# A two-layer decoder trunk on one core: whole instead of halved remainders for the weights of the routed experts

## The edit

In `split_to` on VectorE, for units after U0 (those of the experts), nothing is issued at the first half of a unit; at the second half one operation of 2048 columns waits for ScalarE's second half (`hi_done`) and raises `lo_done`. `lo_half` is no longer raised there. In `unit` on TensorE the wait at such a unit's start is on `lo_done`, that is, for the whole remainder. The units of the stages ahead of the experts are left as they were. ScalarE goes on rounding in two halves, and its instructions, those of SyncE and those of GpSimd keep their order and waits.

```diff
@@ split_to on VectorE
                     s, r = (u - 1) % SPL, (u - 1) % RAW
-                    if at % 2:
+                    if u > U0:
+                        if at % 2 == 0:
+                            dve.wait_ge(hi_done, n.step("unit"))
+                            dve.tensor_tensor(w_lo[:, s, :], raw[:, r, :], w_hi[:, s, :].bitcast(F32),
+                                              ALU.subtract).then_inc(lo_done, 1)
+                    elif at % 2:
                         dve.wait_ge(hi_half, n.step("unit"))
@@ unit on TensorE
-                pe.wait_ge(lo_half, n.step("unit"))
+                in_experts = n.count["u"] > U0
+                pe.wait_ge(lo_done if in_experts else lo_half, n.step("unit"))
                 return s
```

## The computation

```
D_MODEL = 1024
D_FF = (7 * D_MODEL) // 2
N_EXPERTS = 8
...
    def expert_block(args):
        xb, e = args
        return (jax.nn.silu(xb @ w_gate[e]) * (xb @ w_up[e])) @ w_down[e]
...
    y = yb.reshape(P, D)[dest] * g_sorted[:, None].astype(t.dtype)
    out = jax.ops.segment_sum(y, tok_sorted, num_segments=N)
```

## Where the time went without the edit

| | |
|---|---|
| median of 3 runs | 1470.59 us |
| the profiled execution, its own time | 1470.37 us |
| its span in the profile | 1468.8 us |
| TensorE (PE) busy | 1411.0 us (96%) |
| VectorE (DVE) busy | 1215.0 us (83%) |
| ScalarE (ACT) busy | 1008.2 us (69%) |
| chain that ended last | PE 67%, DMA 11%, DVE 10%, ACT 3% |
| HBM | 438.37 MB read, 20.71 MB written, 313 GB/s over the span |

### Its profile

One profiled execution on the slowest core, in us unless ns is written; L12 is line 12 of the kernel. 1 busy time (PEld: TensorE's weight loads), 2 busy tenths in 40 slices (PEclk: granted clock), 3 DMA queues, 4 the chain that ended last, 5 costly groups with the idle time before them and its releaser, 6 DMA issues.

```text
span 1468.8 us, 18954 instructions
## 1 busy us (share of the span) xinstructions
PE 1411.0 (96%) x6739; PEld 1149.5 (78%) x6739; DVE 1215.0 (83%) x1504; ACT 1008.2 (69%) x1287; POOL 124.9 (9%) x175
## 2 busy tenths in 40 slices
PE   8999999999999999999999889999889999989997
PEld 6768888888988888888887678887668887667776
DVE  7775644554886689999999998999998999999897
ACT  7566444444524578877878887878887787888676
POOL 1000400000333084000000000000000000001000
PEclk9999999999999999999999999999999999999999
DMA  9515897554633569999999999999999999999993
GB/s 336 181 59 172 292 411 256 193 172 143 201 117 114 172 242 377 409 377 386 401 376 375 401 395 371 397 398 376 394 401 370 390 405 377 387 408 384 390 399 130
DMA packets 199230, 460.32 MB, mean 313 GB/s; under 512 B 9193, under 2 KB 18465, under 8 KB 199137
## 3 DMA queue, kind: packets, MB, share of 16 engines
q1 hardware_dynamic: 190240, 433.09, 80.2%
q0 software_dynamic: 7168, 25.43, 4.8%
q10 hardware_dynamic: 1728, 0.59, 0.2%
HBM read 438.37 MB, written 20.71 MB: 313 GB/s over the span
## 4 chain that ended last, share of the span: by engine, by line
PE 67%; DMA 11%; DVE 10%; ACT 3%; issue 2%; SPq 0%; DVEq 0%; ACTq 0%
PE bank L1696 20%; PE bank L1698 20%; PE bank L1697 20%; DMA raw<-in_w_gate_moe_dram 4%; DVE w_lo L1067 4%; DVE w_lo L1062 4%; DMA raw<-in_w_down_moe_dram 4%; DMA raw<-in_w_up_moe_dram 3%; ACT w_hi L673 2%; PE bank L1890 1%; PE bank L2061 1%; ACT w_hi L678 1%; PE bank L1702 1%; PE bank L1703 1%; PE bank L1717 0%
## 5 line engine op out<-in xcount | busy, mean ns | idle before, releaser
L673 ACT ACTIVATE w_hi<-raw 128x1024 fp32r<-128x1024 f32 x411 | 436.7, 1062 | 372.6 <-PE bank L1698 291.4
L1062 DVE TENSOR_TENSOR w_lo<-raw,w_hi 128x1024 fp32r<-128x1024 f32 x411 | 504.9, 1228 | 171.0 <-ACT w_hi L673 169.8
L1067 DVE TENSOR_TENSOR w_lo<-raw,w_hi 128x1024 fp32r<-128x1024 f32 x411 | 505.6, 1230 | 0.7 <-ACT w_hi L678 0.7
L1696 PE MATMUL bank<-w_hi,t_hi 128*128 128x512 f32 (+1 forms) x1144 | 450.1, 393 | 5.8 <-DVE w_lo L1062 4.3
L1697 PE MATMUL bank<-w_lo,t_hi 128*128 128x512 f32 (+1 forms) x1144 | 444.3, 388 | 0.0
L678 ACT ACTIVATE w_hi<-raw 128x1024 fp32r<-128x1024 f32 x411 | 430.1, 1046 | 0.9 <-DMA raw<-in_w_in_attn_dram 0.9
L1698 PE MATMUL bank<-w_hi,t_hi 128*128 128x512 f32 x728 | 284.0, 390 | 0.0
L1696 PEld LDWEIGHTS bank<-w_hi,t_hi 128*128 128x128 f32 x1144 | 215.2, 188 | 55.6 <-issue 6.9
L1697 PEld LDWEIGHTS bank<-w_lo,t_hi 128*128 128x128 f32 x1144 | 215.4, 188 | 43.6 <-issue 1.0
L1696 PE MATMUL bank<-w_hi,h_hi 128*128 128x512 f32 x408 | 163.7, 401 | 0.6 <-DVE h_lo L1291 0.5
L1698 PE MATMUL bank<-w_hi,t_lo 128*128 128x512 f32 (+1 forms) x416 | 160.4, 386 | 0.0
(11 more groups left out here) (329 smaller groups left out, 1253.9 us busy)
## 6 DMA issues: line engine op xcount, KB each, us to landing
raw<-in_w_gate_moe_dram SPq DMA_DIRECT2D x112, 1024.0 KB, 13.7
raw<-in_w_up_moe_dram SPq DMA_DIRECT2D x112, 1024.0 KB, 12.2
raw<-in_w_down_moe_dram SPq DMA_DIRECT2D x112, 1024.0 KB, 13.5
raw<-in_w_in_rec_dram SPq DMA_DIRECT2D x16, 1024.0 KB, 5.7
raw<-in_w_gate_dense_dram SPq DMA_DIRECT2D x14, 1024.0 KB, 5.4
raw<-in_w_up_dense_dram SPq DMA_DIRECT2D x14, 1024.0 KB, 6.8
raw<-in_w_down_dense_dram SPq DMA_DIRECT2D x14, 1024.0 KB, 4.9
raw<-in_w_in_attn_dram SPq DMA_DIRECT2D x8, 1024.0 KB, 14.9
```

The source lines that it names most:

```text
L673: act.activation(w_hi[:, (u - 1) % SPL, half], raw[:, r, half], ACT.Copy).then_inc(hi_half, 1)
L1062: dve.tensor_tensor(w_lo[:, s, half], raw[:, r, half], w_hi[:, s, half].bitcast(F32), ALU.subtract).then_inc(lo_half, 1)
L1067: dve.tensor_tensor(w_lo[:, s, half], raw[:, r, half], w_hi[:, s, half].bitcast(F32), ALU.subtract).then_inc(lo_done, 1)
L1696: pe.matmul(o, lh, rh, start=start, stop=False)
```

## Expected

No single engine bounds the kernel: TensorE paces full experts, loads the small experts' blocks, VectorE their down groups. Down groups 6.1, loads 2.5, filled hole -4.7 and additions 1.8 sum to +5.7 us: 1476.3 us, range 1471.0 to 1483.0.

## On the chip

New time over old: 1.0076, so slower.

The changed kernel takes 1481.61 us (median of 4 runs, 1480.86 to 1482.4); beside it, on the same chip, the kernel before took 1470.51 (4 runs, 1470.1 to 1470.79). The ratio is 1.0076, 95% interval 1.0058 to 1.0093: slower by 11.1 us. The forecast was 1476.3 us and slower, its range 1471.0 to 1483.0; so sign and range held, and the size was half of what came.

The account below looks back on a forecast made before the run.

Parts of the forecast that it names:

- Price of the operation: VectorE's whole remainder of 2048 columns lasts 2.30 us (bounds 2.14 and 2.46); about 23 us of busy time saved.
- Full experts, cost 0: In full experts the whole remainder comes later, but about 0.9 us of slack ahead of TensorE hides it: cost 0.
- Down groups, 6.26 us: Small experts' down groups: VectorE waits for ScalarE, period 6.26 against 5.26 us; with the hand-over +6.1 us per small expert.
- Last expert, -4.7 and +1.8: Last expert: a later start fills TensorE's idle hole, -4.7 us; additions to X delay three blocks by 0.6 each, +1.8.
- Loads that run dry, 2.5 us: Near the ends of the middle full experts, loads issued 7.0 us later leave DMA idle: 2.5 us, bounds 0 and 3.4.
- My 1.9 and 1.5: DMA standstill near the ends of the two middle full experts, 1.9 and 1.5 us, at most 3.4 together.
- Catching up: The next small expert regains lateness in its blocks, at 2.21 to 2.36 us a unit against 2.70, over 28 units.
- the last expert's first matmul 6 to 10 us later: Sign that the forecast is right: TensorE starts the last expert 6 to 10 us later than 1334.49.
- Swallowed: Rival: loads never run dry and the last expert's additions find slack; +1.4 us, 1472.0 us; chance 0.18.
- Faster: Rival: VectorE's operation counts and units rounded ahead cover the lost overlap; 3.6 us less, 1467.0 us; chance 0.10.
- The slack is gone: Rival: in full experts each whole unit is 0.1 us late for TensorE; 21 us, 1497 us in all; chance 0.05.
- The rule: Skill's advice, weighed without a size: group operations if the engine is saturated; break them up if an unsaturated engine causes bubbles.

Follow-up runs that it names:

- experiment 2: Whole remainders and whole waits only in the five full experts and each expert's first three units, otherwise the kernel before: 1472.88 us, ratio 1.0021.
- experiment 1: The kernel before with VectorE's halves kept; only TensorE waits for the whole remainder at each expert unit: 1470.33 us, ratio 1.0003.
- experiment 4: The change, but the 14 down units of each small expert in halves as before: 1473.47 us, ratio 1.0023.
- experiment 10: The kernel before with six raw buffers instead of seven: 1472.86 us, ratio 1.0018.
- experiment 7: The change, with a whole unit instead of none between sum and hidden remainder in small experts' down groups, on VectorE and ScalarE: 1498.07 us, ratio 1.0182.
- experiment 8: The kernel before, but small experts' down units and each expert's first three whole, with a whole unit between sum and hidden remainder: 1493.64 us, ratio 1.0164.
- experiment 9: The change, with ScalarE's rounding of the sum behind both halves of the next unit in small experts' down groups: 1473.46 us, ratio 1.0022.

## Review

### Why the prediction was right in sign and half in size

**Price of the operation**: 2.290 against 2.30. Right. The busy time that it saves was put at about 23 us (0.07 a unit) and came out at 17.6 (0.05 a unit); nothing in the sum hung on it.

**Full experts, cost 0**: they became 0.2 to 0.4 us longer each, and TensorE is busy throughout. Right to within that; the slack is not gone. It holds for the change, not everywhere: in experiment 2, where these experts start nearly in time, the two middle ones became 1.0 and 1.2 us longer, TensorE waiting 0.5 and 0.9 us for remainders, and the small ones behind them gave 1.0 of it back. Why the change escapes this I haven't traced.

**Down groups, 6.26 us**: each part is there. The next unit starts 0.94 after the hidden remainder (1101.14 to 1102.08), two units take 4.42 (to 1106.50), the sum 0.42, the rounding with its hand-overs 0.47: 6.25. The last small expert costs 13.5 - 7.4 = 6.1. Right. In the other two TensorE's first down unit is 1.6 and 4.9 late, its next expert 6.7 and 10.0: 5.1 each. There the kernel before had lost a part already. In each of these two experts one group of its own had a period of 6.42 and 6.32 instead of 5.26, and VectorE was idle in it behind ScalarE's first half, which waited for a `w_hi` buffer from TensorE:

```profile
848.04 0.42 DVE L1299 TENSOR_TENSOR work<-bank,work 128x256 f32<-128x256 f32 x1
849.52 1.22 DVE L1062 TENSOR_TENSOR w_lo<-raw,w_hi 128x1024 fp32r<-128x1024 f32 x1 [1.06 <-ACT w_hi L673]
```

```profile
848.43 1.06 ACT L673 ACTIVATE w_hi<-raw 128x1024 fp32r<-128x1024 f32 x1 [1.67 <-PE bank L1703]
```

TensorE had stood idle for 2.44 us ahead of that group, and its granted clock was 0.57 from 844.70 to 848.50, much of it the lower level of 1.2 GHz: its matmuls of 512 columns start 0.43 us apart there, at the upper level 0.23. In the third small expert the clock was 1.00 at this place, behind 2.51 us of idle time, and the period 5.26. Five of the kernels have the half unit there (the one before and experiments 1, 2, 4 and 10), which makes fifteen such groups in their profiles: the ten in which the first unit's matmuls start 0.37 to 0.43 apart took 5.9 to 6.6 us, the five with 0.23 took 5.25 or 5.26. So the loop through TensorE that experiments 7 and 8 closed throughout could close with half a unit too, for one group, where the clock was low. Experiments 2 and 4 had one such group more than the kernel before (6.28 and 6.36 in the third small expert), which may be 1.0 of their 3.0 and 3.6 us.

**Last expert, -4.7 and +1.8**: TensorE, first matmul of units 1, 13 and 14, beside the earlier trace rows:

```profile
1347.98 0.50 PE L1702 MATMUL bank<-w_hi,t_hi 128*128 128x512 f32 x1
...
1380.91 0.48 PE L1702 MATMUL bank<-w_hi,t_hi 128*128 128x512 f32 x1
...
1383.74 0.39 PE L1702 MATMUL bank<-w_hi,t_hi 128*128 128x512 f32 x1
```

Thirteen units take 35.8 us (1383.74 - 1347.98) instead of 40.1; the idle 2.64 is gone: -4.3. From there to the end the lateness grows from 9.1 to 10.6: +1.5. Two of the additions show as waits of TensorE's behind VectorE. The second of them:

```profile
1408.61 0.68 DVE L1331 TENSOR_TENSOR work<-work,bank 128x512 f32<-128x512 f32 x1
1409.20 1.28 DVE L1608 SCALAR_TENSOR_TENSOR X<-work,row_f,X 128x1024 f32<-128x1024 f32 x1
1410.61 6.70 DVE L1062 TENSOR_TENSOR w_lo<-raw,w_hi 128x2048 fp32r<-128x2048 f32 x3
```

```profile
1401.30 0.50 PE L1702 MATMUL bank<-w_hi,t_hi 128*128 128x512 f32 x1 [1.05 <-DVE w_lo L1062]
...
1412.95 0.50 PE L1702 MATMUL bank<-w_hi,t_hi 128*128 128x512 f32 x1 [0.47 <-DVE w_lo L1062]
```

They are 1.05 and 0.47, together 1.5, where 0.6 was worked out for each of three. Right in sum and in mechanism; that the third costs nothing and the first more was not foreseen.

**Loads that run dry, 2.5 us: the step that failed, by its size and its place.** They are 7.4 late. I had looked for the shortest loads near the ends of the middle full experts and held the shift against what an idle queue takes (5.1 to 5.4, rows 9). In the same two windows loads of the change still take 7.0 and 6.9 us or more. The loss is elsewhere: in the down groups themselves, among the loads that their freed buffers let go, the first units of the full expert that follows. DMA there, 852 to 884 us, the kernel before and then the change:

```profile
core 0: us, PE busy (x) PEld busy (x) DVE busy (x) ACT busy (x) POOL busy (x), PEclk, DMA share, GB/s
852.00:868.00 16.00, 12.90 (x59) 10.00 (x58) 16.00 (x20) 13.78 (x19) 0.00 (x0) 1.00 1.04 394
868.00:884.00 16.00, 16.00 (x72) 13.23 (x71) 15.45 (x14) 13.64 (x16) 2.49 (x4) 1.00 1.05 390
```

```profile
852.00:868.00 16.00, 11.91 (x53) 8.46 (x51) 12.99 (x12) 11.89 (x16) 0.00 (x0) 1.00 1.02 381
868.00:884.00 16.00, 13.10 (x54) 9.81 (x54) 14.71 (x10) 12.11 (x16) 0.53 (x1) 1.00 0.98 335
```

And the change with six buffers:

```profile
852.00:868.00 16.00, 11.86 (x50) 8.49 (x51) 13.47 (x11) 12.44 (x17) 0.00 (x0) 1.00 0.98 367
868.00:884.00 16.00, 12.21 (x51) 8.62 (x50) 13.99 (x10) 11.64 (x15) 0.00 (x0) 1.00 0.94 322
```

Issue to landing of the loads issued there, the kernel before (856 to 870), the change (862 to 876) and the change with six buffers (868 to 884):

```profile
DMA to landing us min/median/max: 10.5/10.8/10.9
```

```profile
DMA to landing us min/median/max: 5.4/6.6/6.8
```

```profile
DMA to landing us min/median/max: 5.1/5.8/6.3
```

And the rate of the second window, 868 to 884, in steps of 0.4 us, the kernel before and then the change:

```profile
GB/s 374 394 399 394 358 399 404 369 384 394 394 369 394 399 379 374 399 389 374 394 394 389 364 399 405 369 384 394 394 405 384 430 374 410 399 399 389 369 394 399
```

```profile
GB/s 353 410 410 384 256 261 149 251 338 399 410 404 394 389 379 333 338 364 410 343 210 159 215 348 394 384 364 384 384 277 276 323 358 369 379 297 236 317 374 379
```

The reader is to see the dips: before, no step is under 358 GB/s; in the change it falls to 149 and to 159, 6.0 us apart, about once a group. The mean is 335 GB/s. A group frees two buffers, so SyncE can issue two loads of 1.0486 MB per group; 2.097 MB in 6.26 us are 335 GB/s. The load rate had come down to the group's rate. (To the digit the two agree by the choice of the window: from 862.40 to 874.92, two periods, it is 350, in the period behind that 323.) One load is then worth 3.13 us, above the 2.70 at which loads land; before it was 2.63, below it, and the queue stayed full. So what I should have compared is the new period with two loads: 6.26 against 5.40. That is 0.86 a group; over five groups 4.3, less what the queue still has in hand. With six buffers it has little, and there the three small experts of the change add 5.3, 4.4 and 4.0 to the loads' lateness. With seven the first added 4.0 (0.5 to 4.5), the next one 1.9 (4.1 to 6.0); the last 1.4 came within the third one's blocks and I haven't traced it. My 1.9 and 1.5, of which I took 2.5, stand against these 4.0, 1.9 and 1.4.

By the same comparison the kernel of experiment 9 (5.65 against 5.40) loses little and the kernel before with six buffers (5.26) nothing a group, as measured. How much the queue takes up shows in one load, the seventh of the full expert: it was issued 7.0 late (875.04 instead of 868.03), the very shift of the prediction, and landed 2.95 late (881.79 instead of 878.84). In the windows shown the missing bytes are (394 - 381 + 390 - 335) x 16 us = 1.1 MB, 2.8 us of loading at 390 GB/s; the remainder of the 4.0 falls behind 884 us, where results leave and rows are gathered. I have not taken it apart, and that part of the cause stays open.

With what was measured, the sum is 6.1 + 7.4 - 4.3 + 1.5 = 10.7 us; the spans differ by 10.6. The four are shares of one measured lateness, so that they add up says where it arises and is no further test.

**Catching up** by the next small expert was right to within 1 us: the fifth expert starts 7.1 late and is 4.9 late at its first down unit, where its loads are 4.1 late. What the prediction gave as a sign (the last expert's first matmul 6 to 10 us later) was missed with 13.5, by the same term.

**The rivals.** *Swallowed* fell with the queue, although the sign on which it was to be decided held: the loads near the middle full experts still took over 5.4 us, and even the shortest in the down groups took 5.4. So the sign was ill chosen. *Faster* fell with the period: VectorE did get 17.6 us less busy, and the kernel longer all the same. *The slack is gone* needed more than 3.2 us an operation.

**The rule.** VectorE was busy 92 and 95% in these experts, and yet the grouped operation lost. The Trainium skill, "Perfetto Trace Analysis", section "Optimizing Scalar/DVE Operations", has one sentence for each outcome, and the case falls between them. The one on grouping asks for a saturated engine; VectorE was one in the down groups, with its operations end to end, and grouping lost 1.0 us a group there. The one on breaking instructions up is meant for engines that are not saturated but cause bubbles on others; its outcome is what the traces bear out, as with halves the work was done sooner, but its condition did not hold here. What decided was neither: the half operation filled the wait for ScalarE, and without it VectorE is idle for 0.48 and 0.52 us a group.

### What to carry to other kernels

Before merging two operations, look at what stands between them in program order: an operation that fills the time of an exchange between engines is worth the exchange, not its own overhead (here 0.05 us of busy time saved a unit, and 1.0 us lost a group). A period that grows on an engine has to be held against the transfer rate in the same unit, so many loads freed per period: once the period exceeds what they take and the queue's stock is used up, the loss is paid a second time by the loads. And the filler has an upper size too, which the loop through the buffers sets.

### What I had not expected of the hardware

The DMA engines lost ground while every load of these windows still took 5.4 us or more from issue to landing, at least what one alone takes: of two loads released 2.2 us apart (868.91 and 871.11) the first took 5.4 and the second 6.8 us, and the rate was 335 GB/s at a DMA share of 0.98, against 390 and 1.05 with a full queue. So here neither the mean busy share nor the shortest latency told plainly that the queue ran short; the rate did, above all in short steps. Beyond that, 42 whole down units with a whole unit as the filler (experiment 8, where apart from each expert's first three units all others are halves) cost 23.1 us, more than all 336 of the change.
